# Modulation's later products moved from the even projection into retention and latent preparation

## The diff under test

The 40 half products leave the projection. Retention's first block takes 8 of them (four chunks, `MOD_EARLY`) through one buffer, with two banks of PSUM taken from its ring (four pairs become three); latent preparation takes the other 24 through four buffers, three of them in parts of `proj` that retention has read, placed between its items by `ready(n)`. The bias goes to the end of latent preparation, and the transposes and stores of the rows go into the heads' block. GpSimd makes the decayed queries inside the projection, as soon as their two weight chunks are out, and no longer in retention's first block. The rotary part of the keys is copied for one head, and a DMA spreads it to the others.

```diff
@@ stream
+                if not first:
+                    @block.gpsimd
+                    def _(pool):
+                        pool.wait_ge(ev_a, -(-QUERIES // 2))
+                        pool.wait_ge(ev_d, QUERIES // 2)
...
+        class Modulations:
...
+            def load(self, sp, a):
+                b, v = a % len(self.raw), a // len(self.raw)
+                if v:
+                    sp.wait_ge(self.used, a - len(self.raw) + 1)
+                i, c = self.chunks[a // 2]
+                sp.dma_start(self.raw[b], ada_source(i, c, a % 2)).then_inc(self.loaded[b], 16)
+
+            def product(self, pe, a):
+                b, v = a % len(self.raw), a // len(self.raw)
+                pe.wait_ge(self.loaded[b], 16 * (v + 1))
+                if a % 2 == 0 and a:
+                    pe.wait_ge(self.copied, a // 2)
+                for k in range(KD // 2):
+                    last = T.matmul(self.sums[32 * k:32 * k + 32, :], cond[:, a % 2 * (KD // 2) + k, :], self.raw[b][:, k],
+                                    start=(a % 2 == 0), stop=(a % 2 == 1))
+                last.then_inc(self.used, 1)
...
+        MOD_CHUNKS = [(i, c) for i, c0 in ((0, 4), (1, 0)) for c in range(c0, ADA_CH)]
+        MOD_EARLY = 4
@@ retention
+            mods = Modulations("ret_ada", MOD_CHUNKS[:MOD_EARLY], [at(o, KD // 2, ADA_CW)], at(o + KD // 2 * ADA_CW, ADA_CW), bank(6), bank(7))
...
+                    for a in range(2 * MOD_EARLY):
+                        mods.load(sp, a)
...
                     dchain.step(V.tensor_tensor(dt, ex[:, 0], ex[:, 1], ALU.add))
+                    for n in range(MOD_EARLY):
+                        mods.add(dve, n)
 
                     dve.wait_ge(st_in, 32)
                     dve.wait_ge(kv_out, NT)
...
-                        if t >= 4:
-                            pe.wait_ge(kv_out, t - 3)
+                        if t >= 3:
+                            pe.wait_ge(kv_out, t - 2)
...
+                        if t < MOD_EARLY:
+                            mods.product(pe, 2 * t)
+                            if t:
+                                mods.turn(pe, t - 1)
+                            mods.product(pe, 2 * t + 1)
+                    mods.turn(pe, MOD_EARLY - 1)
@@ latent_attention
+            raws = [at(MLA_OUT, KD // 2, ADA_CW)] + [retired(t, 0, KD // 2, ADA_CW) for t in range(2, NT)]
+            late = MOD_CHUNKS[MOD_EARLY:]
+            mods = Modulations("mla_ada", late, raws, part, bank(6), bank(7))
+            NL = 2 * len(late)
...
-                        copy(kT[MN:MQD], bc(src[MN:MQD, 0:NK * P], 1, MH)).then_inc(done, 1)
+                        copy(kT[MN:MQD, 0], src[MN:MQD, 0:NK * P]).then_inc(done, 1)
...
+            def ready(n):
+                return min(NL, 4 + n * (NL - 4) // (len(items) - 1))
...
+                    for a in range(len(raws)):
+                        mods.load(sp, a)
                     sp.wait_ge(normed, 1)
                     store(sp, O["new_cache_mla_ckv"][0, 0], ck[:, 0, :])
+                    for a in range(len(raws), NL):
+                        mods.load(sp, a)
+                        if a == len(raws) + 4:
+                            sp.wait_ge(ev_a, 2)
+                            sp.dma_start(kT[MN:MQD, 1:MH], bc(kT[MN:MQD, 0], 1, MH - 1)).then_inc(spread, 16)
+                    sp.wait_ge(spread, 16)
...
                     for n, (kind, j) in enumerate(items):
-                        if n >= 4:
-                            pe.wait_ge((ev_a, ev_d)[n % 2], (n - 4) // 2 + 1)
-                        dst = bank(2 * (n % 4), 2)
+                        modulations(ready(n))
+                        if n >= 3:
+                            pe.wait_ge((ev_a, ev_d)[(n - 3) % 2], (n - 3) // 2 + 1)
+                        dst = bank(2 * (n % 3), 2)
@@ build's order
-                jobs += [job] + rest[m:m + 1] * (m < take)
...
+        jobs = [job for chunk_jobs in w_jobs(I["ev_w_in"][0], EV_IN, EV_IN // 16) for job in chunk_jobs]
         stream("ev", jobs, ht, proj, True)
         take_upper()
-        finish_modulation("fm1", [(0, 2 * KD, NMOD), (1, 0, NMOD)], list(range(DEPTH)))
         retention()
```

More of the change, by code:

```diff
@@ L464, in stream @@
             w_raw = at(R, CB)
-            a_raw = [ada_raw(b) for b in range(NA)]
-            part = at(R + CB + NA * HK * ADA_CW, ADA_CW)
+            a_raw = [ada_raw(b) for b in range(NA)] if first else []
+            part = at(R + CB + NA * HK * ADA_CW, ADA_CW) if first else None
+            QUERIES = -(-(RQ + RH * RDK) // IN_CW) * NT
             w_in = sem(f"{name}_win")
@@ L600, in _ @@
                     act.drain()
+                if not first:
[3 more added lines that the diff above has]
+                        pool.wait_ge(ev_d, QUERIES // 2)
+                        queries = dst[:, :, RQ:RQ + RH * RDK].rearrange("p t (h d) -> p t h d", h=RH)
+                        decayed = at(R + CB, NT - 1, RH, 2, RDK)
+                        for t in range(1, NT):
+                            nc.gpsimd.tensor_tensor(decayed[:, t - 1], bc(queries[:, t], 2, 2),
+                                                    bc(dec_tab[:, 0].rearrange("p d h -> p h d"), 3, RDK), ALU.mult)
+                        pool.drain()
                 @block.vector
@@ L623, in _, with __init__, copy, turn @@
                     dve.drain()
+        class Modulations:
+            def __init__(self, name, chunks, raw, part, sums, turns):
+                self.chunks, self.raw, self.part, self.sums, self.turns = chunks, raw, part, sums, turns
+                self.loaded = [sem(f"{name}_in{b}") for b in range(len(raw))]
+                self.used, self.copied, self.turned, self.added = (sem(f"{name}_{n}") for n in ("used", "copied", "turned", "added"))
+            def load(self, sp, a):
[13 more added lines that the diff above has]
+                last.then_inc(self.used, 1)
+            def copy(self, act, n):
+                act.wait_ge(self.used, 2 * n + 2)
+                if n:
+                    act.wait_ge(self.turned, n)
+                A.copy(self.part, self.sums).then_inc(self.copied, 1)
+            def turn(self, pe, n):
+                pe.wait_ge(self.copied, n + 1)
+                if n:
+                    pe.wait_ge(self.added, n)
+                for q in range(4):
+                    last = T.transpose(self.turns[:, q * P:(q + 1) * P], self.part[:, q * P:(q + 1) * P], ident)
+                last.then_inc(self.turned, 1)
+            def add(self, dve, n):
+                i, c = self.chunks[n]
+                dve.wait_ge(self.turned, n + 1)
+                V.tensor_reduce(modc[:, i, 4 * c:4 * c + 4, :],
+                                self.turns.rearrange("p (q j m) -> p q m j", q=4, j=4)[:, :, 0:2, :],
+                                AX.X, ALU.add).then_inc(self.added, 1)
@@ L942, in retention @@
             kv = at(o, NT, RH, RDV); o += NT * RH * RDV
-            qq = at(o, NT - 1, RH, 2, RDK); o += (NT - 1) * RH * 2 * RDK
-            SH = o
+            SH = R + RH * P + NT * RH * RDV
             kk = at(o, NT, RH, 2, RDK); o += NT * RH * 2 * RDK
             ex = at(o, 2, RH, P); o += 2 * RH * P
-            assert o <= ARENA, o
-            qv = proj[:, :, RQ:RQ + RH * RDK].rearrange("p t (h d) -> p t h d", h=RH)
+            mods = Modulations("ret_ada", MOD_CHUNKS[:MOD_EARLY], [at(o, KD // 2, ADA_CW)], at(o + KD // 2 * ADA_CW, ADA_CW), bank(6), bank(7))
+            o += (KD // 2 + 1) * ADA_CW
+            QQ = R + SPLIT + KD * IN_CW
+            assert o <= QQ, o
+            qq = at(QQ, NT - 1, RH, 2, RDK)
             kvw = proj[:, :, RK:RK + RH * RDK].rearrange("p t (h d) -> p t h d", h=RH)
@@ L982, in _ @@
                         dchain.join(dve)
[L984 to L990, removed]
                 @block.tensor
@@ L995, in _ @@
                         pe.wait_ge(kk_done, t + 1)
-                        if t >= 4:
-                            pe.wait_ge(kv_out, t - 3)
+                        if t >= 3:
+                            pe.wait_ge(kv_out, t - 2)
                         for h in range(RH):
-                            last = T.matmul(bank(2 * (t % 4), 2)[:, h * RDV:(h + 1) * RDV],
+                            last = T.matmul(bank(2 * (t % 3), 2)[:, h * RDV:(h + 1) * RDV],
                                             kk[:, t, h].rearrange("p d k -> p (d k)"),
@@ L1011, in _ @@
                         act.wait_ge(kv_done, t + 1)
-                        A.copy(kv[:, t], bank(2 * (t % 4), 2).rearrange("p (h v) -> p h v", h=RH)).then_inc(kv_out, 1)
+                        A.copy(kv[:, t], bank(2 * (t % 3), 2).rearrange("p (h v) -> p h v", h=RH)).then_inc(kv_out, 1)
+                        if t < MOD_EARLY:
+                            mods.copy(act, t)
                     for t in range(NT):
@@ L1026, in retention @@
             rt = at(o, 2, RH); o += 2 * RH
-            assert o <= ARENA
+            assert o <= QQ
```

(88 more changed lines are left out.)

## What the kernel has to compute

```python
def _modulation(cond, w, b):                 # w: 1024 x 6144 for each layer
    return jax.nn.silu(cond) @ w + b

def _block(x, mod, mixer, ln, moe):
    sh1, sc1, g1, sh2, sc2, g2 = jnp.split(mod[:, None, :], 6, axis=-1)
    y, extras = mixer(x * (1.0 + sc1) + sh1)
    x = _layer_norm(DEEPNORM_ALPHA * x + g1 * y, ln[0], ln[1])
    x = _layer_norm(DEEPNORM_ALPHA * x + g2 * _hier_moe(x * (1.0 + sc2) + sh2, *moe), ln[2], ln[3])
    return x, extras

def _even_mixer(h, wts, ctx=None, rope=None):
    rq, rk, rv, rg, mq, ckv, kr = _split_cols(h @ w_in, EV_WIDTHS)
    ...
    o, s_f, s_b = _bidir_retention(q, k, v, lg_f, lg_b, s_f0, s_b0)
    ret_out = jax.nn.silu(rg) * _merge_heads(_head_norm(o))
    ...
    k_m = jnp.concatenate([_heads(ckv_all @ w_uk, MLA_HEADS), ...], axis=-1)
    v_m = _heads(ckv_all @ w_uv, MLA_HEADS)
    mla_out = _merge_heads(_softmax_attention(q_m, k_m, v_m, (MLA_NOPE + MLA_ROPE) ** -0.5))
    out = jnp.concatenate([ret_out, mla_out], axis=-1) @ w_out
```

## The kernel as it stood

| | us |
|---|---|
| median of 3 runs (lowest, highest) | 1723.41 (1720.35, 1723.74) |
| span of the profiled execution | 1718.0 |
| even projection: stretch 75 to 345 us of it, TensorE busy | 270.0 of 270 |
| stretch 345 to 386 us (retention's first block), TensorE busy | 17.2 of 41 |
| stretch 424 to 470 us (most of latent preparation), TensorE busy | 25.7 of 46 |

### Its profile

How to read it: one execution, slowest core, us unless ns; L and a number is a source line. 1 busy time by engine, 2 the same in 40 slices (tenths; PEclk the granted TensorE clock), 3 DMA queues, 4 the chain that set the end, 5 groups by cost and what they waited for, 6 DMA issues and landing times. The chain is left out here.

```text
span 1718.0 us, 23422 instructions
## 1 busy us (share of the span) xinstructions
PE 1447.2 (84%) x8501; PEld 1099.9 (64%) x8502; DVE 893.3 (52%) x1518; ACT 599.0 (35%) x1030; POOL 202.2 (12%) x167
## 2 busy tenths in 40 slices
PE   4699999947599899589998499988997886999960
PEld 1588888847466545366665499987994454666640
DVE  1411212175458363545665747537984755645548
ACT  2311212143345202134554641116773122544433
POOL 1100000021000013220110200000000251101126
PEclk9899999979799899789999699997997997999985
DMA  7466654640100450348996522210005316978863
GB/s 289 182 223 229 235 198 173 180 93 1 33 1 1 167 178 25 159 167 299 387 395 234 199 74 75 74 44 10 1 2 175 121 42 252 344 286 307 325 211 130
DMA packets 81565, 280.10 MB, mean 163 GB/s; under 512 B 12456, under 2 KB 35728, under 8 KB 59440
## 3 DMA queue, kind: packets, MB, share of 16 engines
q1 hardware_dynamic: 70496, 239.15, 38.8%
q0 software_dynamic: 10096, 36.33, 6.0%
q10 hardware_dynamic: 864, 3.15, 0.4%
HBM read 249.00 MB, written 34.85 MB: 165 GB/s over the span
## 5 line engine op out<-in xcount | busy, mean ns | idle before, releaser
L548 PEld LDWEIGHTS psum<-exact 128*128 128x128 f32 x1920 | 236.2, 191 | 46.9 <-issue 46.9
L548 PE MATMUL psum<-exact 128*128 128x258 f32 x1920 | 246.0, 287 | 13.1 <-PEq L393 13.1
L2001 PE MATMUL psum<-exact,exact 128*128 128x512 f32 x912 | 230.6, 408 | 1.9 <-DVE exact L2145 1.9
L2001 PEld LDWEIGHTS psum<-exact,exact 128*128 128x128 f32 x912 | 171.2, 188 | 54.9 <-issue 17.2
L2296 PE MATMUL psum<-exact,exact 128*128 128x256 f32 x1440 | 176.1, 285 | 5.5 <-DVE exact L2403 5.5
L2296 PEld LDWEIGHTS psum<-exact,exact 128*128 128x128 f32 x1440 | 175.1, 194 | 5.9 <-DVE exact L2403 5.9
L836 PE MATMUL psum<-higher 128*128 128x512 f32 x400 | 174.0, 595 | 2.7 <-PEq L763 1.4
L2010 PE MATMUL psum<-lower,higher 128*128 128x512 f32 x304 | 141.1, 607 | 0.9 <-issue 0.3
L836 PEld LDWEIGHTS psum<-higher 128*128 128x128 f32 x400 | 75.8, 191 | 95.5 <-issue 93.9
L2154 DVE TENSOR_TENSOR exact<-higher,exact 128x2048 fp32r<-128x2048 f32 x40 | 91.7, 2292 | 55.2 <-ACT exact L2101 55.2
L618 DVE COPY lower<-psum 128x258 f32<-128x258 f32 x40 | 17.1, 426 | 155.9 <-PE psum L548 155.9
(11 more groups left out here) (331 smaller groups left out, 2178.5 us busy)
## 6 DMA issues: line engine op xcount, KB each, us to landing
lower<-in_moe_w SPq DMA_DIRECT2D x56, 1024.0 KB, 8.4
higher<-in_ada_w SPq DMA_DIRECT2D x48, 1024.0 KB, 4.9
higher<-in_moe_w SPq DMA_DIRECT2D x40, 1024.0 KB, 7.8
y_rows<-higher SPq DMA_DIRECT2D x32, 512.0 KB, 5.7
higher<-in_ev_w_in SPq DMA_DIRECT2D x15, 1032.0 KB, 6.9
higher<-in_od_w_in SPq DMA_DIRECT2D x12, 1024.0 KB, 4.9
lower<-mod_rows SPq DMA_DIRECT2D x14, 512.0 KB, 8.5
higher<-in_ev_w_out SPq DMA_DIRECT2D x4, 1536.0 KB, 12.8
```

What stands on the lines that cost most here:

```text
L548: last = T.matmul(bank(g % W_BANKS)[:, 0:cw], a, b[:, k], start=(k == 0 and m == 0), stop=(k == KD - 1 and m == 2))
L2001: last = T.matmul(bank(2), a[:, k, :], w, start=(k == 0 and m == 0), stop=(k == KD - 1 and m == 2))
```

## On the chip

New time over old: 1.0296, so slower.

The changed kernel takes 1771.18 us (median of four runs, 1766.56 to 1774.82) against 1721.88 us for the kernel before in the same measurement: a ratio of 1.0296, with a 95% interval of 1.0272 to 1.0320. It is slower by 49 us, more than twice the forecast 22 us, and outside the range. The profiled execution's span is 1764.8 us (1718.0 before).

A forecast was written before the change was run, and what follows sets the result against it. The prediction took the projection as bound by TensorE and the returning products as bound by loads; with barriers ending all three stages, the sums add: 1723 - 50 + 38 + 35 = 1746 us. It predicted 1745 us, from 1728 to 1761 us.

The forecast's parts named there:

- The projection, forecast -50 us with the dropped block: Even projection, bound by TensorE: forty products and twenty turns leaving give 48 us, the bias and row-writing block about 2 us.
- Retention's first block, forecast +38 us: Retention's first block: eight single-buffer loads delay VectorE's state chain, ending some 70 us after the block's begin instead of 32.
- the eight rounds: Retention's first block: load, product and semaphores through one buffer, 6.3 us a round, 50 us for eight, 53 us in all.
- Latent preparation, forecast +35 us: Latent preparation: 24 loads streaming through four buffers at 414 GB/s need 61 us; stage 70 to 75 us instead of 37.
- The queries that GpSimd made earlier, forecast as worth nothing: GpSimd's decayed queries, made earlier in the projection: nobody waited for them, so no gain.
- The way to a faster kernel, a lone load at the streaming rate: Lone load at 2.6 us a megabyte: retention grows by 18 us only, kernel 1716 us; chance of faster 0.07.

## Looking back

### Why the prediction was wrong

The direction held; the time did not (forecast +22 us, measured +49 us). The main cause of the slowdown is the wait for the modulation's weights to be loaded again into a buffer just read. In the projection these loads lay behind a TensorE that was never idle; in the two stages that got the products they lie open, one after the other through a single buffer in retention, and behind DMA engines at 404 to 422 GB/s in latent preparation. With every buffer in both stages filled only once, and all products kept, the first score of the latent heads began at 487.4 us, against 533.0 us in the changed kernel and 483.3 us before: 45.6 us of the 49.7 us.

The sum with its measured parts: up to retention's first operation, the shorter projection and the dropped bias block give 60.5 us back. Waiting for reloads takes 32.7 us in retention and 16.4 us in latent preparation (each with the other stage left as it was). In latent preparation 28 half products with their turns take 42.4 us, of which TensorE's own time is 37.8 us, and the rest of the new arrangement takes 6.0 us. The products with the first load take 12.9 us in retention. So even with the reloads away the move only breaks even: TensorE has to do the same products, and in latent preparation it was not idle enough to take them for nothing.

**The projection, forecast -50 us with the dropped block, measured -60.5 us.** The reason held, the size was low. The forecast took 48 us for the products and turns, less than their records of 54.6 us for what they overlap, and by the trace of the kernel before they did hold TensorE for about 49 us from start to start. But the projection became 56 us shorter: its own 1920 matmuls took 240.8 us between the products and 232.9 us without them. TensorE's weight loads had stood idle 41 times for 46.9 us ahead of these matmuls and did so once, for 12.1 us, after. That fits a product which also holds up the next tile's weight load; no run tests it. Between VectorE's last operation of the projection and the first of retention there were 3.8 us before and 0.45 us after.

**Retention's first block, forecast +38 us, measured +45.6 us.** The mechanism is the one that was forecast: one load after another through the single buffer, with VectorE's state chain behind the last addition. With the reloads away the block fell from 77.2 to 44.5 us, and the state chain began 0.7 us after the last addition's start. The size was low: the forecast had 53 us for the eight rounds, and the last addition ended at 61.8 us. A round took 6.7 us instead of 6.3, of which the load is 4.8 us; the first product began only 9.0 us after the block's begin, and behind the last load its product, the states' products and the turn took another 6.0 us. The Trainium skill says in "DMA: Bandwidth & Descriptors", section "Anatomy of one DMA", of a DMA issued by GpSimd that about 2.0 us are fixed, whatever the size, most of it for the confirmation that the last byte has landed. These loads are issued by SyncE; the trace agrees in size, since a load that stood alone took 4.8 us and products in the stream of four followed one another every 2.49 us (472.74, 475.23, 477.71 us), 2.3 us less. What the 2.3 us consist of, no run here shows.

**Latent preparation, forecast +35 us, measured +64.6 us: this step failed.** The time is that from the end of retention's state chain to the first score, 98.4 us before and 163.0 us after. It failed in three places, and the last of them hid a part of the other two.

- A miscount: the forecast said that the stage "takes 24 loads", but 40 less 8 is 32, and eight loads more at 2.49 us are 20 us.
- A wrong limit: it took the stage for bound by loads alone and the products for work that fills an idle engine. With 32 loads its way of working gives 90 to 95 us for the stage; from the stage's first VectorE operation to the first score it took 108.6 us. With 28 of the 32 loads left out that fell by 16.4 us only; with 14 of the 16 chunks left out as well, by another 42.4 us.
- A misreading: it said that the stage "ran 37 us" before, which is up to the first of two copies by VectorE at its end. The second began at 481.6 us, so the stage ran 43.4 us, and 70 to 75 us for it would have been some 29 us more and not 35.

```profile
481.60 1.23 DVE L1489 COPY higher<-psum 128x1024 f32<-128x1024 f32 x1 [5.64 <-PE psum L1572]
```

Before the change TensorE was busy for 33.4 of 47 us there (437 to 484 us), and its 14 us of idle time, more than half of it ahead of its first item, could not take in 40 us of products. Its queue is in program order, so its own items waited behind products that waited for loads: from 452 to 463 us it was busy for 3.7 of 11 us, as SyncE waited 6.7 us for the first head's copy before it issued the keys' spread and the loads behind it. With the copy for all heads put back on ScalarE that hole closed, one of 4.4 us opened at the same place, and the kernel took 1767.07 us; whether the spread costs anything stays open. Later the loads waited behind its items (493 to 532 us: 35.6 of 39 us busy, the DMA engines at 0.62).

The misses partly cancelled: the forecast had 10.5 us too little gain in the projection, against 7.6 us too little loss in retention and 29.6 us in latent preparation.

**The queries that GpSimd made earlier, forecast as worth nothing.** In the changed kernel that came out, since VectorE had its own work of retention done at 302 us and then waited 51.7 us for the modulation's turns. The reason, that nobody waited for GpSimd, is right but left something out. While GpSimd made the queries, VectorE made the decayed keys: those five operations took 12.75 us before and 5.77 us after, single ones 2.95 us beside GpSimd and 1.22 us without it. With all products taken out of retention its first block took 28.3 us, against 31.7 us before the change, which fits the faster keys; no run puts the queries back alone. The Trainium skill says in "GPSIMD Engine Reference", section "Specifications", that GpSimd shares its way into SBUF with VectorE, and that they contend where a VectorE instruction has two inputs in SBUF. These have two, and the trace agrees.

**The way to a faster kernel, a lone load at the streaming rate,** did not come: a lone load took 4.8 us, and not 2.6.

### What to carry to other kernels

Before work is moved to where an engine looks idle, price two things in the new place: the operand loads, which may have been free only because the old place was bound by something else, and the engine's own time there, by its busy share of that stage and its order of instructions. One buffer that is loaded, read and loaded again pays the whole latency in every round: the same half product cost 6.1 us behind one buffer in retention and 2.8 us behind four in latent preparation. And count the pieces from the code, moved and left, before multiplying.

### What the runs showed of the hardware

- VectorE's operation with two inputs in SBUF (128x1024 float32) took 2.95 us while GpSimd worked on SBUF, and 1.22 us alone; GpSimd's own four operations took 2.67 us on the mean beside it, and 2.45 us inside the projection.
- The same eight matmuls of a half product took 1.94 us where TensorE had idled for 3.8 to 5.5 us ahead of them (retention, granted clock 0.67 on the mean of 293 to 352 us, between the levels of 1.2 and 2.4 GHz) and 1.06 us in the busy stretch from 493 us on (granted clock 1.00). With retention's buffer filled only once, where the idle time ahead of them was gone, it was 1.06 us from the third product on. So the waits also came with slower products.
- Four loads of 1 MB in flight kept the DMA engines full at 404 to 422 GB/s; one at a time, in retention, gave 160 GB/s, the states' own transfers included.
